# Hybrid decoder block on 8 cores: the S5 B tables are made on VectorE, the first norm's root and scale columns by ScalarE

**Profile.** The page is one execution under the profiler, slowest core; times in us unless marked ns, Lnnn a source line. Parts: engine busy times, 40 slices in busy tenths (PEclk is TensorE's granted clock), DMA queues, the critical chain, the costliest instruction groups (busy, mean ns, idle before and its releaser), DMA issues.

```text
span 1860.6 us, 29322 instructions; the slowest of 8 cores (1849.7 to 1860.6 us)
## 1 busy us (share of the span) xinstructions
PE 1734.5 (93%) x11220; PEld 960.3 (52%) x11220; DVE 693.2 (37%) x1166; ACT 453.7 (24%) x777; POOL 324.9 (17%) x400
## 2 busy tenths in 40 slices
PE   3558898999999999999999999999999999999997
PEld 1247784555476676644444444444444444444476
DVE  4895436889923424334531111111111011101255
ACT  2301336777331221331430000000000000001232
POOL 2753110434503213100000000000000000001010
PEclk9778898999999999999999999999999999999998
DMA  9979485555595866599836655634464434426522
GB/s 248 192 144 231 87 200 108 120 116 120 137 171 111 160 108 115 110 248 173 150 69 116 113 97 105 113 57 74 77 111 70 87 70 72 87 47 104 99 92 92
DMA packets 54439, 223.35 MB, mean 120 GB/s; under 512 B 6944, under 2 KB 23328, under 8 KB 34976
## 3 DMA queue, kind: packets, MB, share of 16 engines
q0 software_dynamic: 25056, 165.69, 51.0%
q1 hardware_dynamic: 27520, 52.13, 8.9%
q10 hardware_dynamic: 1728, 3.65, 0.6%
HBM read 369.55 MB, written 13.37 MB: 206 GB/s over the span
## 4 chain that ended last, share of the span: by engine, by line
PE 83%; DVE 10%; issue 3%; DMA 3%; ACT 1%; DVEq 0%; POOL 0%; ACTq 0%; SPq 0%; POOLq 0%
PE psum L1205 33%; PE psum L1215 16%; PE psum L1100 6%; PE psum L1196 6%; PE psum L1091 4%; PE psum L968 4%; PE psum L1034 3%; DVE h L1669 1%; PE psum L1178 1%; DVE w L1811 1%; DMA cl_all<-clo 1%; PE psum L1077 1%; PE psum L1152 1%; DMA ring<-w_mod 1%; PE psum L907 1%
## 5 line engine op out<-in xcount | busy, mean ns | idle before, releaser
L1205 PE MATMUL psum<-h,ring 128*128 128x512 bf16 x2816 | 609.1, 379 | 0.0
L1205 PEld LDWEIGHTS psum<-h,ring 128*128 128x128 bf16 x2816 | 275.2, 98 | 333.1 <-issue 2.3
L2082 DVE TENSOR_TENSOR act<-psum,sgb 128x512 bf16<-128x512 f32 x88 | 60.9, 692 | 528.8 <-PE psum L1205 528.2
L1567 ACT ACTIVATE sgb<-psum 128x512 bf16<-128x512 f32 x88 | 52.4, 597 | 692.3 <-PE psum L1205 692.3
L1215 PE MATMUL psum<-act,ring 128*128 128x512 bf16 x836 | 180.8, 379 | 2.1 <-DVE act L2082 2.1
L2012 DVE SCALAR_TENSOR_TENSOR x<-psum,g,x 128x512 f32<-128x512 f32 (+1 forms) x109 | 74.8, 686 | 281.6 <-PE psum L1215 219.9
L1215 PEld LDWEIGHTS psum<-act,ring 128*128 128x128 bf16 x836 | 81.7, 98 | 101.2 <-issue 3.0
L1215 PE MATMUL psum<-act,kept 128*128 128x256 bf16 (+1 forms) x858 | 125.0, 308 | 0.0
L1034 PE MATMUL psum<-h,ring 128*128 128x512 bf16 x512 | 120.6, 390 | 4.1 <-ACT h L1286 3.7
L1100 PE MATMUL psum<-ring,h 128*128 128x256 bf16 x1024 | 113.3, 273 | 0.0
L1091 PE MATMUL psum<-h,ring 128*128 128x512 bf16 x512 | 111.7, 379 | 0.0
(11 more groups left out here) (268 smaller groups left out, 1791.7 us busy)
## 6 DMA issues: line engine op xcount, KB each, us to landing
ring<-w_gu POOLq DMA_DIRECT2D x44, 1024.0 KB, 8.5
ring<-w_ada POOLq DMA_DIRECT2D x32, 1024.0 KB, 12.9
ring<-w_in POOLq DMA_DIRECT2D x24, 1024.0 KB, 11.7
xb<-xT SPq DMA_DIRECT2D x16, 1024.0 KB, 21.5
ring<-w_mod POOLq DMA_DIRECT2D x14, 1024.0 KB, 15.6
ring<-w_out POOLq DMA_DIRECT2D x14, 1024.0 KB, 14.2
ring<-w_dn POOLq DMA_DIRECT2D x19, 704.0 KB, 6.5
kept<-w_dn POOLq DMA_DIRECT2D x13, 704.0 KB, 25.2
```

The source lines that it names most:

```text
L1205: ins = e.matmul(p, w[:, int(kind == "up"), kc, :], t.h2[:, kc, tok(g)], start=(kc == 0), stop=(kc == 15))
L1567: e.activation(t.sgb[k % 2][:], p, AF.Silu).then_inc(free_of(s, gates[k]), 1)
L2082: e.tensor_tensor(t.act[:, f % 22, tok(g)], p, t.sgb[k % 2][:], op=ALU.mult).then_inc(free_of(s, ("up", f, g)), 1)
```

**Timings so far.**

| what | before |
|---|---|
| time, median of 3 (lowest to highest) | 1862.5 us (1859.05 to 1863.83) |
| the profiled execution: its own time, span of its slowest core | 1861.65 us, 1860.6 us |
| TensorE matmul busy over the span | 93% |
| TensorE busy 0 to 350 us, 350 to 520, 520 to 600, 600 to 800, 800 to 1860 | 255.5, 163.8, 77.7, 193.0, 1044.4 us |
| VectorE busy in 0-50, 50-100, 100-125, 125-150, 150-175, 175-200, 200-225, 225-250 us | 26.0, 43.7, 24.6, 23.5, 15.0, 5.2, 11.4, 11.4 us |
| DMA engines busy in the same stretches | 0.97, 0.95, 0.92, 0.69, 0.94, 0.80, 0.42, 0.79 |
| granted TensorE clock in the same stretches | 0.93, 0.70, 0.72, 0.93, 1.00, 0.80, 0.80, 1.00 |
| one streamed column on TensorE (12 matmuls, L936) | 1.4 to 2.7 us |
| chain of waits: the store of the first C table to its landing | 42.25 us, lasting 19.79 us |

**Reference program.**

```python
mod = (silu(c) @ w_ada + b_ada)[:, None, :]            # sh1, sc1, g1, sh2, sc2, g2
h = rms_norm(x, norm1_w) * (1.0 + sc1) + sh1
q, k, v, g, u = split(h @ w_in)                        # 4 heads of 256; u: 64 groups of 16
ret = head_group_norm(retention(rotary(q), rotary(k), v), ret_norm_w)
ret_out = silu(g) * ret
# S5: lam_bar = exp(lam dt), b_bar = ((lam_bar - 1) / lam) B; scan of lam_bar over b_bar u
ssm = real(C @ states) + D * u
ssm_out = gelu(ssm) * sigmoid(gelu(ssm) @ w_glu + b_glu)
x = x + g1 * (concat(ret_out, ssm_out) @ w_out)
h = rms_norm(x, norm2_w) * (1.0 + sc2) + sh2
gate, up = split(h @ w_gate_up)
x = x + g2 * ((silu(gate) * up) @ w_down)
out = rms_norm(x, final_norm_w)
```

**Patch.** The 16 B tables (`xe`) are made by VectorE, all of them behind the streamed K tiles, and Pool issues its transfers with nothing between them. ScalarE makes the root of the prefix norm straight from the bank, with the factor and the epsilon in the operation, and the scale columns a1 as well, with scale n1w and bias (1 + b) n1w; VectorE's copies of both are gone. C tables, shift columns, states, sums and the first S5 units take other places in the orders, and block a0 1 is loaded into the extra slot.

```diff
 STREAM = [("kp", 0, q) for q in range(4)] + [("vp", 0, q) for q in range(2)]
-SH_BEHIND = (("kp", 1, 1), ("kp", 1, 3), ("kp", 2, 1), ("kp", 2, 3), ("vp", 2, 3), ("kp", 3, 1), ("kp", 3, 3), ("u", 0, 0))
+SH_BEHIND = (("kp", 1, 1), ("kp", 1, 2), ("kp", 2, 1), ("kp", 2, 3), ("kp", 3, 1), ("kp", 3, 3), ("vp", 3, 1), ("vp", 3, 3))
...
-            i = u.index(("kp", h, 1)) + 1
+            i = u.index(("kp", h, 2 if h == 1 else 1)) + 1
             u[i:i] = states(h - 1)
-    for i, name in enumerate(SH_BEHIND[:7]):
+    for i, name in enumerate(SH_BEHIND):
         u = put_after(u, name, ("sh", i))
-    u = put_after(u, ("kp", 2, 1), ("tot1", 2))
-    return put_after(u, ("kp", 2, 3), ("bc1", 2))
+    u = put_after(u, ("vp", 2, 1), ("tot1", 2))
+    return put_after(u, ("vp", 2, 3), ("bc1", 2))
...
-    u = [("u", 0, 0), ("sh", 7), ("u", 0, 1)] + states(3) + [("su", 0), ("tot1", 3), ("u", 0, 2), ("bc1", 3), ("u", 1, 0)]
-    u += [("u", 0, 3), ("su", 1), ("u", 1, 1), ("u", 1, 2), ("u", 1, 3)] + pair("t", 0)
+    u = [("u", 0, 0), ("u", 0, 1)] + states(3) + [("su", 0), ("u", 1, 0), ("tot1", 3), ("u", 0, 2), ("bc1", 3), ("u", 1, 2)]
+    u += [("su", 1), ("u", 0, 3), ("u", 1, 1), ("u", 1, 3)] + pair("t", 0)
...
-    b += [("wkp", 1), ("wvp", 1), ("a0", 0), ("wkp", 2), ("wvp", 2), ("a0", 1), ("a0", 2), ("wkp", 3), ("a0", 3)]
-    return b + [("a0", 4), ("a0", 5), ("wvp", 3), ("a0", 6), ("a0", 7)]
+    b += [("wkp", 1), ("wvp", 1), ("a0", 0), ("a0", 1), ("wkp", 2), ("wvp", 2), ("a0", 2), ("a0", 3), ("wkp", 3)]
+    return b + [("a0", 4), ("wvp", 3), ("a0", 5), ("a0", 6), ("a0", 7)]
...
         n = (0, 1, 2, EX)[b[1] % 4] if b[0] == "a1" else {("wkp", 0): 3, ("wvp", 0): 4}.get(b)
+        if b == ("a0", 1):
+            n = EX
...
             e.wait_ge(s.h1a, 32)
+            full_wait(e, t, s, ("sh", 7))
...
         pool_load(e, d, t, s, block)
-    pc = Chain(e, s.pc)
-
-    def xe(cc, r):
...
-        pc(e.tensor_tensor(t.pb[0][:], bre, x, op=ALU.mult))
-        pc(e.tensor_tensor(t.pb[1][:], bim, y, op=ALU.mult))
-        pc.sync()
-        e.tensor_tensor(t.po[n][:], t.pb[0][:], t.pb[1][:], op=ALU.add if r else ALU.subtract).then_inc(s.xc, 1)
-
-    for n in range(6):
-        xe(n // 2, n % 2)
     for q in range(4):
         e.wait_ge(s.d_x[4 + q], 16)
     for block in (("a1", 3), ("wvp", 0), ("a1", 4), ("a1", 5)):
         pool_load(e, d, t, s, block)
-    for n in range(6, 9):
-        xe(n // 2, n % 2)
     pool_load(e, d, t, s, ("a1", 6))
     pool_load(e, d, t, s, ("a1", 7))
-    for n in range(9, 12):
-        xe(n // 2, n % 2)
     pool_load(e, d, t, s, ("wkp", 1))
-    xe(6, 0); xe(6, 1)
     pool_load(e, d, t, s, ("wvp", 1))
-    xe(7, 0); xe(7, 1)
     pool_load(e, d, t, s, ("a0", 0))
+    pool_load(e, d, t, s, ("a0", 1))
     pool_load(e, d, t, s, ("wkp", 2))
-    for i in range(2):
-        full_wait(e, t, s, ("ada", i))
-    for r in range(2):
-        e.memset(t.XE[r][:], 0.0).then_inc(s.mem, 1)
...
-    pending = early_blocks()[14:] + [("wu", 0), ("wu", 1)] + middle_blocks()[:3]
+    pending = early_blocks()[15:] + [("wu", 0), ("wu", 1)] + middle_blocks()[:3]
...
+    for r in range(2):
+        e.memset(t.XE[r][:], 0.0).then_inc(s.mem, 1)
...
-            e.wait_ge(s.am, i - 1)
+            e.wait_ge(s.am, 2 * i - 2)
...
     def root0(g):
-        freed_wait(e, s, ("n1", g))
-        e.sqrt(t.rb1[g][:], t.rb1[g][:]).then_inc(s.rbs, 1)
+        p = full_wait(e, t, s, ("n1", g))
+        e.activation(t.rb1[g][:], p, AF.Sqrt, scale=1.0 / D, bias=t.eps[:, 0:1]).then_inc(free_of(s, ("n1", g)), 1)
...
         if k in CL_SQUARE:
             cl_out(CL_SQUARE.index(k))
-    cl_out(6)
-    root0(0)
+    cl_out(4)
     for k in range(16):
         square0(1, k)
+        if k == 0:
+            root0(0)
+        if k in CL_SQUARE1:
+            cl_out(5 + CL_SQUARE1.index(k))
     e.copy(t.vdecb[:], t.vdec).then_inc(s.vdb, 1)
     root0(1)
     for i in range(8):
...
             e.wait_ge(s.pe_mod, i + 1)
         else:
             full_wait(e, t, s, ("ada", i % 2))
-        e.copy(t.mraw[:, 2 * i:2 * i + 2], bank_of(t, ("ada", i % 2))[:, 2 * i:2 * i + 2]).then_inc(s.am if i < 6 else free_of(s, ("ada", i % 2)), 1)
+        for j in (2 * i, 2 * i + 1):
+            last = i >= 6 and j % 2
+            e.activation(t.a1[:, j:j + 1], bank_of(t, ("ada", i % 2))[:, j:j + 1], AF.Identity, scale=t.n1w[:, j:j + 1], bias=t.b1n[:, j:j + 1]).then_inc(
+                free_of(s, ("ada", i % 2)) if last else s.am, 1)
...
     state(0)
-    values(1, 0, 2); squares(2, 0, 8); values(1, 2, 4); squares(2, 8, 16)
+    values(1, 0, 4); squares(2, 0, 4)
     state(1)
+    squares(2, 4, 12); values(2, 0, 2); squares(2, 12, 16)
     root(2)
-    shifts(2, 0, 4); values(2, 0, 2); shifts(2, 4, 6); values(2, 2, 4); shifts(2, 6, 10)
+    values(2, 2, 4)
+    shifts(2, 0, 8)
     state(2)
-    shifts(2, 10, 14)
-    values(3, 0, 4)
-    squares(3, 0, 8)
-    shifts(2, 14, 16)
-    squares(3, 8, 16)
-    state(3)
+    shifts(2, 8, 12)
+    values(3, 0, 2); shifts(2, 12, 14)
+    squares(3, 0, 4); values(3, 2, 4); shifts(2, 14, 16); squares(3, 4, 16)
...
+    state(3)
     su_out(0); u_out(0, 0); u_out(0, 1)
     root(3)
     u_out(0, 2)
-    shifts(3, 0, 16)
-    u_out(0, 3)
+    shifts(3, 0, 8)
+    u_out(1, 2)
+    shifts(3, 8, 16)
+    su_out(1); u_out(0, 3); u_out(1, 0)
     xe_out(0, 0); xe_out(0, 1)
-    su_out(1); u_out(1, 0); u_out(1, 1)
+    u_out(1, 1)
     tables(0)
-    u_out(1, 2); u_out(1, 3)
+    u_out(1, 3)
     lbt(0)
...
-CL_SQUARE = (8, 9, 11, 13, 14, 15)
-CL_ACT = 7
-CL_FIRST = 13
-CL_BEHIND = {7: 10, 9: 11, 11: 12, 13: 13}
+CL_SQUARE = (9, 12, 14, 15)
+CL_SQUARE1 = (3, 7, 11, 15)
+CL_ACT = 9
+CL_FIRST = 12
...
+    dv(e.tensor_scalar(t.b1p[:], t.bada[:, 1, :], 1.0, None, op0=ALU.add)); e.memset(t.eps[:], EPS).then_inc(s.ep, 1)
+    dv.sync()
+    e.tensor_tensor(t.b1n[:], t.b1p[:], t.n1w, op=ALU.mult).then_inc(s.ep, 1)
...
     def prefix(k):
 
-        i = k // 2
-        if k % 2 == 0:
-            if i < 6:
-                e.wait_ge(s.am, i + 1)
-            else:
-                freed_wait(e, s, ("ada", i % 2))
-            for j in (k, k + 1):
-                e.scalar_tensor_tensor(t.a1[:, j:j + 1], t.mraw[:, j:j + 1], t.b1p[:, j:j + 1], t.n1w[:, j:j + 1], op0=ALU.add, op1=ALU.mult).then_inc(s.a1c, 1)
-            e.wait_ge(s.a1c, k + 2)
+        if k in (13, 15):
+            freed_wait(e, s, ("ada", (k // 2) % 2))
+        else:
+            e.wait_ge(s.am, k + 1 if k < 14 else 14)
         for g in range(2):
...
     def inverse(g):
 
         unit = ("n1", g)
-        p = full_wait(e, t, s, unit)
-        e.tensor_scalar(t.rb1[g][:], p, 1.0 / D, EPS, op0=ALU.mult, op1=ALU.add).then_inc(free_of(s, unit), 1)
-        e.wait_ge(s.rbs, g + 1)
+        freed_wait(e, s, unit)
         e.reciprocal(t.rb1[g][:], t.rb1[g][:]).then_inc(s.rb, 1)
...
+    def xe(n):
+
+        cc, r = n // 2, n % 2
+        if n == 0:
+            e.wait_ge(s.prep, PREP_END)
+        c4 = slice(4 * cc, 4 * cc + 4)
+        bre, bim = [x[:, c4, :].unsqueeze(2).to_broadcast([128, 4, 8, 16]) for x in (t.bbre, t.bbim)]
+        pre, pim = [x[:, 0:8, c4].rearrange("p e q -> p q e").unsqueeze(3).to_broadcast([128, 4, 8, 16]) for x in (t.PWre, t.PWim)]
+        x, y = (pim, pre) if r else (pre, pim)
+        if n:
+            e.wait_ge(s.xc, n)
+        dv(e.tensor_tensor(t.pb[0][:], bre, x, op=ALU.mult))
+        dv(e.tensor_tensor(t.pb[1][:], bim, y, op=ALU.mult))
+        dv.sync()
+        e.tensor_tensor(t.po[n][:], t.pb[0][:], t.pb[1][:], op=ALU.add if r else ALU.subtract).then_inc(s.xc, 1)
+
+    for n in range(6):
         clx(n)
     inverse(0)
-    clx(7); clx(8); clx(9)
+    clx(6); clx(7); clx(8); clx(9)
     inverse(1)
...
+    def xes(lo, hi):
+        for n in range(lo, hi):
+            xe(n)
+
+    k_prefix(0, 0); k_prefix(0, 1); k_prefix(0, 2); k_prefix(0, 3)
+    clx(12); clx(13); k_prefix(1, 0); clx(14); k_prefix(1, 1); sh_in(0); clx(15); k_prefix(1, 2); sh_in(1); xe(0); k_prefix(1, 3)
+    xes(1, 7); k_prefix(2, 0); adds1(2, 0, 4); k_prefix(2, 1); sh_in(2); xe(7)
+    k_prefix(2, 2); xe(8); k_prefix(2, 3); sh_in(3)
+    adds1(2, 4, 16); mean1(2); diag1(2)
+    xes(9, 16)
+    scaled1(2, 0, 8)
+    k_prefix(3, 0); k_prefix(3, 1); sh_in(4); scaled1(2, 8, 10)
+    k_prefix(3, 2); k_prefix(3, 3); sh_in(5); scaled1(2, 10, 12)
+    sh_in(6); scaled1(2, 12, 14); adds1(3, 0, 4); sh_in(7); scaled1(2, 14, 16)
+    adds1(3, 4, 8)
     adds1(3, 8, 16); mean1(3); diag1(3); scaled1(3, 0, 16)
 
```

More of the change, by code:

```diff
@@ L237, in banks @@
         where[name] = (bank, count[bank])
-        count[bank], last[bank] = count[bank] + 1, UNITS.index(("vp", 3, 1)) if name == ("bc1", 2) else i
+        count[bank], last[bank] = count[bank] + 1, UNITS.index(("u", 0, 0)) if name == ("bc1", 2) else i
     return where
@@ L369, in place @@
```

(30 more changed lines are left out.)

**Outcome.** About level: a run takes 0.29% more time than it did.

The changed kernel takes 1866.7 us (median; 1863.5 to 1868.4 without one disturbed execution), the kernel before 1860.8 us in the same series: ratio 1.0029, 95% interval 1.0018 to 1.0041. The forecast was 1843.5 us.

What follows compares the result with a forecast made beforehand. Up to about 145 us TensorE waits for ScalarE's squares and VectorE's h columns; later TensorE at 99% bounds the kernel. 11 + 17 - 5 - 4 = 19 us; 1862.5 - 19 = 1843.5 us, range 1830 to 1857.

Steps and rivals of the forecast that it cites:

- The next blocks come with less lead: 5 us: Given back: with DMA 69 to 94% busy, the next blocks come with less lead, costing 5 us.
- the late loads: 4 us: Third quarter's mean and scaling move behind the V tiles; last x loads start later, the 8.9 us wait grows by 4 us.
- Later the kernel is TensorE at 99% and should hand on what is won: After the streamed K and V tiles, at about 145 us: TensorE is 99% busy, so earlier gains should reach the end.
- The other side that I had named: Stream gain lost to transfers; late sums and tables ahead of K rotations cost 35 us: 1870 us; slower by over 0.3%: 0.06.
- The start of the h columns, 11 us earlier: Before the stream: direct root and faster VectorE tables start the h columns 11 us earlier; first store's slot wait stays.
- In the stream, 17 us: Scale columns, h operations and two C tables leave or shorten VectorE's work: 27 us together, 17 us counted because of transfers.
- 48 operations in a stretch where VectorE is half idle; no loss: Given back: VectorE gets 48 operations of some 0.7 us, 34 us, where it is half idle; no loss.

**Why the prediction was wrong.**

**The main cause.** I forecast 19 us less, and it was 6 us more. The stream of K and V tiles did end earlier, by 13.8 us. What was lost stands behind it, on a serial path that TensorE's share of busy time hides: the squares of quarter 2, their sums, the scaling, which frees the buffer for x of quarter 3, that load, its sums, its h columns, and S5. The new order put the scaling of the last two chunks behind the last shift columns, and these wait for TensorE's last V tile. With those two chunks alone moved ahead, the changed kernel takes 1851.3 and 1851.6 us in its two undisturbed executions of twelve (a stretch at a lower clock, last section, hides it in the others): 15 us less than the 1866.7 us of the changed kernel, of which 8 us at the least are this edit's by the profiled executions, and 9 us less than the kernel before. With the late order put into the kernel before, that takes 1871.4 us against 1860.5 us beside it, and its median core takes 10.6 us more. This one link is larger than the whole loss of 6 us.

**"The next blocks come with less lead: 5 us" and "the late loads: 4 us", the steps that failed.** I saw both and took each for a few us beside the path. The first did not come as I meant it: the waits for weights behind the stream fell from about 7 us to under 4 us (medians of the eight cores). The second is the path. Both together I put at 9 us, and what was lost behind the stream was 18 us: the stream ended 13.8 us earlier, and S5 began 4.5 us later. I took 8.9 us for the wait for the sums of quarter 3 and added 4; it was the wait for both quarters, 5.1 and 3.9 us, and both together became 21.2 us. I looked at VectorE's operation and its length (two of 0.7 us), and not at what it stands behind and what it sets free.

**"Later the kernel is TensorE at 99% and should hand on what is won".** That premise hid the path. It comes near only from 800 us on (1044.4 us busy of 1060). From 145 to 340 us TensorE was busy for 172.4 us of 195, 88%, and after the change for 158.0 us, 81%. Between the end of the stream and S5 its waits grew from 22.4 to 38.2 us. The other side that I had named, with late sums and tables ahead of the K rotations in waits and lower clock, at 1870 us and a chance of 0.06, is near what came; only the gain of the stream was not lost to transfers, as I had it there.

**"The start of the h columns, 11 us earlier".** It was 8.4 us. The reason was right in kind: the longest wait for squares fell from 9.4 us to 4.9 us. One wait for the stores stayed, as forecast: VectorE stood 9.0 us for the slot of a C table's store and ScalarE 8.0 us for that table. Where the other 2.6 us went is open.

**"In the stream, 17 us".** It was 5.4 us (13.8 minus 8.4). VectorE's own part was right: 32 h columns took 36.5 us and take 21.6 us, 14.9 us less where I had 14.6 us. But the engine then stood 12.6 us waiting for scale columns, since DMA was busy without a gap from 50 to 175 us. I had capped the gain for that, not by enough: the weights asked for at 77.2 and 80.4 us were used at 105.8 and 112.8 us, and no faster VectorE moves these. With the B tables back on Pool the stream ended 6.7 us later, and with ScalarE's root and scale columns as the only change to the kernel before it ended 4.5 us earlier.

**"48 operations in a stretch where VectorE is half idle; no loss".** This failed too. With the tables back on Pool the K and V tiles ended 11.0 us earlier and core spans were 11.6 us shorter, of which up to 4 us may be the difference between two series of runs. VectorE was half idle on average, but two tables stood ahead of the last twelve sums and seven, 15 us, between the mean and the scaling, which then waited 4.4 us for the last table's store, while it idled 10.7 us just before the squares came, where four of them would have fitted. Idle share says whether work fits, not whether it is in front of somebody. These tables and the late stores (below) hold the same wait, for the sums of quarter 2: 13.2 us with both, 5.7 to 6.9 us with the tables on Pool, 6.3 us with the stores moved. The rest of it is there without either.

**A backlog that the faster stream made itself.** The 4 MB of x for quarter 2 were asked for at 109 to 119 us instead of 127 to 144 us, now beside Pool's weights, and landed after 21 to 46 us instead of 5 to 17 us, so that the last of it was there at 161.5 us instead of 148.9 us; the last C tables' stores, behind it on the same queue, took 34 to 47 us instead of 2 to 18 us. So the squares of quarter 2 began at 187.6 us (183.8 us in another kernel with the same orders up to there) where it had been 183.4 us: no earlier than before the change, behind a stream that ended 13.8 us earlier. That the earlier requests made the loads slow is the reading of these times and was not tested by itself; that the stores behind them held the squares was: with these four stores on ScalarE's queue and the two chunks moved ahead, the squares began at 173.7 us, the median core took 6.5 us less than with the two chunks alone, and undisturbed executions took 1845.7 to 1846.6 us, near the 1843.5 us that I had forecast for the change as it was. What the effects are worth together with the tables put in VectorE's gaps was not tried.

**What to carry to other kernels.**

When a stage ends earlier, follow the next serial path (the load that waits for a buffer, the buffer that waits for an operation, the operation that waits for its place in an in-order queue) before counting the gain, and price a moved operation by what it stands behind and what it frees, not by its length. Where transfers are busy without a gap, an engine that gets faster also brings the next transfers forward into the same queue; look at what then lands behind them, small stores above all.

**What the runs showed of the hardware.**

**A third clock level, which can hide a gain.** The windows of the kernel with the tables back on Pool, core 0 and core 6 of the same execution, 340 to 490 us:

```profile
340.00:490.00 150.00, 150.00 (x1173) 76.02 (x1171) 117.32 (x203) 99.32 (x161) 54.43 (x59) 0.82 0.56 116
```

```profile
340.00:490.00 150.00, 145.69 (x1263) 77.61 (x1261) 136.98 (x237) 102.73 (x167) 66.45 (x69) 0.99 0.59 129
```

Six of the eight cores ran 160.5 us at a granted clock of 0.81, neither of the two usual levels; it began between 325 and 330 us, soon after a stretch at half speed (0.50 from 315 to 320 us), and the spans of these cores are 1868.8 to 1871.4 us where the other two have 1849.0 and 1849.7 us. It came in pairs of cores. This is the one trace that holds such a stretch; in the other executions it is told from a core's mean granted clock over its whole span (0.955 to 0.963, with 0.966 or more on cores without it) and a longer span. Of all core spans, 0 of 72 of the changed kernel show it, 6 of 304 of the kernel before, 22 of 96 with the two chunks moved ahead, 12 of 80 with the stores on ScalarE's queue as well, 34 of 48 with the tables on Pool, 0 of 32 and 2 of 80 in the two variants of the kernel before. It is why three kernels whose cores are 11 to 22 us faster measure as no gain in the time of the slowest core. The share does not follow the speed of the kernel: the fastest one has 12 of 80. What sets it off was not found. The Trainium skill, "TensorE: Matmul & The Clock Gate", section "Seeing it yourself", tells of a peak-current limiter that takes a whole die to 13/16 of the clock once three of its cores run dense matmuls, and holds it while the load lasts. The level agrees with 0.81; the rest does not: here it took pairs of cores, lasted 160.5 us, and all four cores of a die otherwise ran dense matmuls at 1.00 for 1,000 us (800 to 1800 us, 99% busy).

**Pool and VectorE beside each other.** In the kernel before, an h operation takes 0.7 us alone and mostly 1.5 us or more beside Pool's table operations; one of 3.1 us lies beside two of Pool's. All 32 take 36.5 us there and 21.6 us with no table on Pool. The Trainium skill, "SBUF — State Buffer", section "SBUF: two separate sides", has it that a VectorE operation with two SBUF inputs and a GpSimd operation that reads SBUF lock each other out for a whole instruction. The direction and size agree; whether the lock holds for a whole instruction is not shown here.
